# Fewer banks for own projections, one more for tiles, and the norm work in other places of the order

### What does this kernel compute?

```python
h = rmsnorm(x, norm_g)
p = jnp.einsum('btd,dn->btn', h, w_in)
(a_b, a_c, a_u, a_z, r_q, r_k, r_v, r_z, c_glu, c_z,
 m_q, m_k, m_v, m_o, m_z, m_i, m_f, g_all) = jnp.split(p, _split_points(), axis=-1)
conv_a, new_buf_a = causal_dwconv(a_c * a_u, buf_a, conv_a_w)
o_a = jax.nn.silu(a_z) * (a_b * conv_a)
...
ret, new_s_ret = retention_chunked(rq, rk, heads(r_v, RET_HEADS), s_ret)
o_r = jax.nn.silu(r_z) * head_norm(ret, ret_gn_g).astype(dt)
...
conv_c, new_buf_c = causal_dwconv(glu_v * jax.nn.sigmoid(glu_g), buf_c, conv_c_w)
conv_c = conv_c + conv_c_b.astype(dt)
o_c = jax.nn.silu(c_z) * jax.nn.silu(layernorm(conv_c, ln_c_g, ln_c_b))
...
o_m = jax.nn.silu(m_z) * head_norm(hm, ml_gn_g).astype(dt)
proj = jnp.einsum('btnw,nwd->btnd', branches, w_br)
gates = jax.nn.sigmoid(g_all.reshape(bsz, T, N_BRANCH, D_MODEL))
y = jnp.einsum('btd,de->bte', jnp.sum(gates * proj, axis=2), w_out)
return x + y, states        # and a last rmsnorm on x + y
```

### Which lines change?

The u banks go from 4 to 3 and the t banks from 2 to 3. In the plan, the sum of squares of the own tokens is cut into rms0 (first 4 of 8 matmuls, before tile (0, 0)) and rms (the others, after it), and the drains of the first two units (raw) follow it; h comes after tile (0, 2) instead of after the own unit and drain that follow that tile. The small gate weights (wi) are prepared before the first pair's weights are scaled. The first weights come in one transfer, behind both halves of the own tokens, where they came in two, each behind a half. In the last pair, the step w and the LayerNorm steps are moved later and apart. The result is scaled and stored in two parts and not in three. All arithmetic is otherwise the same.

```diff
@@ -51,11 +51,11 @@
 NE = 60
 
 RING, PAIR_SLOTS = 8, 4
-BANKS = 4
+BANKS, T_BANKS = 3, 3
 PRODS = 4
 WARM = 17
 HALVES = (slice(0, KD // 2), slice(KD // 2, KD))
-Y_PARTS = (slice(0, 4), slice(4, 6), slice(6, 8))
+Y_PARTS = (slice(0, 4), slice(4, 8))
 BRANCHES = (0, 3, 2, 1)
 GATE_ORDER = [n * KD + j for n in BRANCHES for j in range(KD)]
 
@@ -137,7 +137,7 @@
 
     def attention(g):
 
-        a = [[("w",)]] if g == "m" else []
+        a = [[], [("w",)]] if g == "m" else []
         a += [[("at", g, x)] for x in ("kt", "vt", "kts", "vts", "sc", "scs")]
         b = [[]] + [[("at", g, x, i)] for i in (0, 2) for x in ("num", "nums")] + [[]]
         norms = [("pre", g, x) for x in (("den", "gate", "stat", "aggr") if g == "m" else ("stat", "aggr"))]
@@ -154,17 +154,20 @@
     def own_kv(p, i):
         unit(PAIRS[p][0] + "kv"[i], PAIRS[p][1], pair_items[p][i])
 
-    plan.extend([("hx",), ("xsq",), ("scale", 0), ("scale", 1), ("wi",)])
+    plan.extend([("hx",), ("xsq",), ("wi",), ("scale", 0), ("scale", 1)])
     pair_split(0)
     own_kv(0, 0)
-    plan.extend([("xp", 0), ("rms",)])
     own_kv(0, 1)
-    plan.extend([("raw", 0), ("raw", 1), ("xp", 1)])
+    plan.extend([("xp", 0), ("rms0",), ("xp", 1)])
     for p in range(len(PAIRS)):
         for j in range(PT):
             plan.append(("tile", p, j))
             if p != 1 or j > 1:
                 plan.append(("evac", p, j))
+            if (p, j) == (0, 0):
+                plan.extend([("rms",), ("raw", 0), ("raw", 1)])
+            if (p, j) == (0, 2):
+                plan.append(("h",))
             if p == 0:
                 if j + 2 < PT:
                     plan.append(("xp", j + 2))
@@ -177,8 +180,6 @@
                 elif j < 3:
                     own_kv(1, j - 1)
                     plan.append(("raw", j + 1))
-                    if j == 2:
-                        plan.append(("h",))
                 elif j < PT - 1:
                     own_unit()
                 if j == 4:
@@ -201,8 +202,9 @@
                 if p == LAST_PAIR["m"]:
                     attn_q.extend(attention("m")[0])
                 elif p == len(PAIRS) - 1:
-                    conv_q.extend([[], [("turn", "k"), ("add1",)], [], [], [("ln1",)], [], [("add2",)], [], [("ln2",)], [], [], [("ln3",)],
-                                   [("xres",)]])
+                    conv_q.extend([[], [("turn", "k")]] + [[]] * 9)
+                    conv_q.extend([[("add1",)], [], [], [("ln1",)], [], [], [("add2",)], [], [], [], [("ln2",)], [], [],
+                                   [("ln3",)], [("xres",)]])
             if PAIRS[p][0] == "m" and j == 1:
                 plan.append(("ncol", p))
             if j == 2 and p + 1 < len(PAIRS):
@@ -500,7 +502,7 @@
         assert ext_at + 4 * KD * N <= ext_end
 
         u_bank = [ctx.enter_context(nc.psum_tensor(f"u_bank{i}", [P, 512], F32)) for i in range(BANKS)]
-        t_bank = [ctx.enter_context(nc.psum_tensor(f"t_bank{i}", [P, 512], F32)) for i in range(2)]
+        t_bank = [ctx.enter_context(nc.psum_tensor(f"t_bank{i}", [P, 512], F32)) for i in range(T_BANKS)]
         x_bank = [ctx.enter_context(nc.psum_tensor(f"x_bank{i}", [P, 512], F32)) for i in range(2)]
 
         x_in = [sem(f"x_in{i}") for i in range(2)]
@@ -510,7 +512,7 @@
         gain_set, rope_in, gate_in, hist_in = sem("gain_set"), sem("rope_in"), sem("gate_in"), sem("hist_in")
         tables_in = sem("tables_in")
         xres_in = sem("xres_in")
-        ready, ones_set, first_half = sem("ready"), sem("ones_set"), sem("first_half")
+        ready, ones_set = sem("ready"), sem("ones_set")
         scaled_by_pool, scaled_by_dve = sem("scaled_by_pool"), sem("scaled_by_dve")
         pool_own, squares_added = sem("pool_own"), sem("squares_added")
         prior_high = sem("prior_high")
@@ -620,12 +622,9 @@
             def whole(dst, src, landed):
                 sp.dma_start(dst[tuple(slice(None) for _ in dst.shape)], src).then_inc(landed, 16)
 
-            (_, n), slot = ITEMS[fresh[0]]
             for i, ks in enumerate(HALVES):
                 sp.dma_start(x_own[:, ks], xown[:, ks]).then_inc(x_in[i], 16)
-                cs = slice(4 * P * i, 4 * P * i + 4 * P)
-                sp.dma_start(w_raw[:, slot, ks].rearrange("p k c -> p (k c)"),
-                             wa[n][:, cs]).then_inc((first_half, w_in[slot])[i], 16)
+            load(fresh[0])
             load(fresh[1])
             prior(0)
             prior(1)
@@ -655,10 +654,9 @@
                     sp.wait_ge(hist_out, 32)
                     sp.dma_start(x_res[:, :, :], xown[:, :, own]).then_inc(xres_in, 16)
 
-            for i in (0, 2):
-                dve_did(sp, ("finish",), i + 1)
-                sp.dma_start(y[:, Y_PARTS[i]], yt[:, Y_PARTS[i]]).then_inc(y_out, 16)
-            sp.wait_ge(y_out, 48)
+            dve_did(sp, ("finish",))
+            sp.dma_start(y[:, Y_PARTS[0]], yt[:, Y_PARTS[0]]).then_inc(y_out, 16)
+            sp.wait_ge(y_out, 32)
 
         @block.gpsimd
         def _(pool):
@@ -771,8 +769,7 @@
                 if u >= BANKS:
 
                     drained(pe, u - BANKS)
-                if u:
-                    pe.wait_ge(w_in[slot], 16 * USE[it])
+                pe.wait_ge(w_in[slot], 16 * USE[it])
                 if kind == "br":
                     once(("o", i[0]), dve_did, o_last[i[0]])
                 elif (kind, i) in RAW_OWN:
@@ -789,7 +786,6 @@
                     else:
                         if u == 0 and k in (0, KD // 2):
                             dve_did(pe, ("hx",), 2 if k else 1)
-                            pe.wait_ge(*((w_in[slot], 16) if k else (first_half, 16)))
                         x = (hx if (kind, i) in RAW_OWN else hf)[:, k, TW - w:TW]
                     mm = pe.matmul(u_bank[u % BANKS][:, 0:w], w_raw[:, slot, sub * blocks + k], x, start=(k == 0),
                                    stop=(k == blocks - 1))
@@ -799,10 +795,10 @@
                 p, j = s[1:]
                 t = p * PT + j
                 hi, lo = w_high(p), w_lo[p % 2]
-                if t >= 2:
-
-                    pe.wait_ge(k_stored, t - 1)
-                out = t_bank[t % 2]
+                if t >= T_BANKS:
+
+                    pe.wait_ge(k_stored, t - T_BANKS + 1)
+                out = t_bank[t % T_BANKS]
                 c_hi, c_lo = (GW, 2 * P + 8) if p == 0 else (2 * P, 2 * P)
 
                 def high(k):
@@ -855,11 +851,15 @@
                     mm = small(xb(s)[:, j:j + 1], p_sum[:, j], ones[:, 0:1])
                 mm.then_inc(x_pe, 1)
 
-            def rms(s):
+            def rms0(s):
                 act_did(pe, ("xsq",))
                 pe.wait_ge(ready, 1)
-                for k in range(KD):
-                    mm = small(xb(s)[:, 0:TW], ones[:, :], x_sq[:, k], k == 0, k == KD - 1)
+                for k in range(KD // 2):
+                    small(xb(("rms",))[:, 0:TW], ones[:, :], x_sq[:, k], k == 0, False)
+
+            def rms(s):
+                for k in range(KD // 2, KD):
+                    mm = small(xb(s)[:, 0:TW], ones[:, :], x_sq[:, k], False, k == KD - 1)
                 mm.then_inc(x_pe, 1)
 
             def ifo(s):
@@ -1224,8 +1224,6 @@
             def scale(s):
                 i = s[1]
                 slot = ITEMS[PAIR_ITEMS[0][i]][1]
-                if i == 0:
-                    dve.wait_ge(first_half, 16)
                 dve.wait_ge(w_in[slot], 16)
                 TT(w_sc[0][:, :, half(i)], w_raw[:, slot], ng[:, :].unsqueeze(2).to_broadcast([P, KD, P]),
                    ALU.mult).then_inc(scaled_by_dve, 1)
...
```

More of the change, by code:

```diff
@@ L302 @@
              "rtok": 1, "ext": 1, "pre": 1, "norm2": 1, "ln1": 1, "ln2": 1, "ln3": 1,
-             "a_out": 1, "ncol": 1, "vscale": 1, "finish": 3}
+             "a_out": 1, "ncol": 1, "vscale": 1, "finish": 2}
 def act_parts(step):
@@ L323, in count_parts @@
     for s in PLAN:
-        if s[0] in ("load", "unit", "raw", "scale", "split", "tile", "evac", "add1", "add2"):
+        if s[0] in ("load", "unit", "raw", "scale", "split", "tile", "evac", "add1", "add2", "rms0"):
             continue
@@ L997, in _ @@
                 small(x_bank[1][:, 0:P], ones[:, :], ones[:, :])
-            walk({"unit": unit, "tile": tile, "rms": rms, "rtok": rtok_, "ifo": ifo, "ift": ift, "g2": g2, "g3": g3, "g4": g4,
+            walk({"unit": unit, "tile": tile, "rms0": rms0, "rms": rms, "rtok": rtok_, "ifo": ifo, "ift": ift, "g2": g2, "g3": g3, "g4": g4,
                   "w": w, "state": state, "at": attend, "ln1": ln1, "ln2": ln2, "ysum": ysum})
@@ L1092, in evac @@
                     dve_did(act, ("g5",))
-                b = t_bank[t % 2]
+                b = t_bank[t % T_BANKS]
                 scale = vs[:, int(g == "r"), j, h:h + 1] if p else 1.0
@@ L1264, in raw @@
                 dve.wait_ge(unit_done, u + 1)
-                TT(mats[UNITS[u][0]][:, UNITS[u][1]], u_bank[u][:, 0:N], rbc[:, own], ALU.mult).then_inc(unit_by_dve, 1)
```

(3 more changed lines are left out.)

### What does the profiler show before the change?

The page is one execution under the profiler, slowest core; times in us unless marked ns, Lnnn a source line. Parts: engine busy times, 40 slices in busy tenths (PEclk is TensorE's granted clock), DMA queues, the critical chain, the costliest instruction groups (busy, mean ns, idle before and its releaser), DMA issues.

```text
span 445.9 us, 9040 instructions; the slowest of 8 cores (443.8 to 445.9 us)
## 1 busy us (share of the span) xinstructions
PE 428.1 (96%) x3681; PEld 422.1 (95%) x3681; DVE 191.4 (43%) x588; ACT 127.4 (29%) x304; POOL 76.5 (17%) x82
## 2 busy tenths in 40 slices
PE   7979999999999999999999999999599999999994
PEld 7979999999999999999999999999599999999994
DVE  5887436334931701424684354258630243111213
ACT  2755134142211311311631241212352131111132
POOL 0599500003111003003000300003100000111320
PEclk9999999999999999999999999999899999999998
DMA  7997432334543343245224312734018689999941
GB/s 215 323 328 276 128 102 94 111 128 102 145 152 110 120 147 136 97 126 159 95 96 128 137 69 94 210 118 96 6 35 257 208 282 304 268 296 296 287 134 49
DMA packets 22928, 72.05 MB, mean 162 GB/s; under 512 B 3784, under 2 KB 5320, under 8 KB 22888
## 3 DMA queue, kind: packets, MB, share of 16 engines
q1 hardware_dynamic: 22120, 70.13, 50.4%
q0 software_dynamic: 480, 1.19, 0.8%
q10 hardware_dynamic: 288, 0.17, 0.1%
HBM read 69.74 MB, written 1.73 MB: 160 GB/s over the span
## 4 chain that ended last, share of the span: by engine, by line
PE 86%; DVE 7%; DMA 3%; ACT 1%; SPq 1%; issue 1%; DVEq 0%; ACTq 0%
PE u_bank L794 47%; PE t_bank L809 10%; PE t_bank L815 10%; PE t_bank L812 10%; PE x_bank L849 7%; DMA p_raw<-in_xp 3%; DVE p_lo L1254 1%; PE x_bank L942 1%; DVE hf L1268 1%; DVE rt L1604 0%; DVE k_st L1334 0%; DVE rope_tmp L1325 0%; PE x_bank L869 0%; DVE yt L1631 0%; DVE stat L1592 0%
## 5 line engine op out<-in xcount | busy, mean ns | idle before, releaser
L794 PE MATMUL u_bank<-hf,w_raw 128*128 128x132 f32 (+2 forms) x1472 | 181.3, 278 | 3.7 <-DVEq L1215 3.7
L794 PEld LDWEIGHTS u_bank<-hf,w_raw 128*128 128x128 f32 x1472 | 174.1, 189 | 4.9 <-issue 4.8
L812 PE MATMUL t_bank<-w_lo,p_hi 128*128 128x256 f32 x448 | 117.0, 279 | 0.0
L812 PEld LDWEIGHTS t_bank<-w_lo,p_hi 128*128 128x128 f32 x448 | 81.5, 190 | 0.0
L809 PE MATMUL t_bank<-w_hi,p_hi 128*128 128x256 f32 (+1 forms) x280 | 74.0, 293 | 0.0
L815 PE MATMUL t_bank<-w_hi,p_lo 128*128 128x256 f32 (+1 forms) x280 | 70.8, 281 | 0.0
L809 PEld LDWEIGHTS t_bank<-w_hi,p_hi 128*128 128x128 f32 x280 | 50.3, 191 | 0.3 <-issue 0.2
L815 PEld LDWEIGHTS t_bank<-w_hi,p_lo 128*128 128x128 f32 x280 | 50.0, 190 | 0.1
L678 POOL TENSOR_TENSOR w_sc<-w_raw,ng 128x1024 f32<-128x1024 f32 x14 | 28.3, 2049 | 127.1 <-DMA w_raw<-in_wa 123.5
L809 PE MATMUL t_bank<-w_hi_packed,p_hi 128*128 128x256 f32 x168 | 48.5, 289 | 0.0
L815 PE MATMUL t_bank<-w_hi_packed,p_lo 128*128 128x256 f32 x168 | 46.6, 277 | 0.0
(11 more groups left out here) (299 smaller groups left out, 457.8 us busy)
## 6 DMA issues: line engine op xcount, KB each, us to landing
w_raw<-in_wa SPq DMA_DIRECT2D x63, 512.0 KB, 4.0
w_raw<-in_wg SPq DMA_DIRECT2D x32, 512.0 KB, 5.2
w_raw<-in_wb SPq DMA_DIRECT2D x16, 512.0 KB, 5.2
w_raw<-in_wo SPq DMA_DIRECT2D x8, 512.0 KB, 5.2
p_raw<-in_xp SPq DMA_DIRECT2D x7, 512.0 KB, 16.0
x_own<-in_xown SPq DMA_DIRECT2D x2, 326.0 KB, 5.6
x_res<-in_xown SPq DMA_DIRECT2D x1, 528.0 KB, 6.7
s_smp<-in_st SPq DMA_DIRECT2D x1, 516.0 KB
```

What stands on the lines that cost most here:

```text
L794: mm = pe.matmul(u_bank[u % BANKS][:, 0:w], w_raw[:, slot, sub * blocks + k], x, start=(k == 0), stop=(k == blocks - 1))
L812: pe.matmul(out[:, 0:2 * P], p_hi[:, j, k], lo[:, k], start=False, stop=False)
```

### What were the times without the change?

| what | value |
|---|---|
| time, median of 2 runs | 448.66 us (447.1 to 450.21) |
| the profiled execution's own time | 447.7 us |
| its span on the slowest core | 445.9 us |
| spans of the 8 cores | 443.8 to 445.9 us |
| PE busy | 428.1 us, 96% of the span |
| DVE, ACT, POOL busy | 191.4, 127.4, 76.5 us |
| PE idle, longest waits | 4.7, 3.7 and 1.7 us |
| granted TensorE clock, the slowest core's mean | 0.992 of full |
| HBM read | 69.74 MB |

### Faster or slower?

The kernel now needs 2.3% less time.

The changed kernel takes 439.74 us in its profiled execution, where the kernel before took 447.7. Over all undisturbed runs the ratio is 0.9769, with a 95% interval of 0.9728 to 0.981. Applied to the 448.66 us of before, that is 438.3 us (436.5 to 440.1), a scaled number and not a measured time: the undisturbed runs of the changed kernel took 439.7 to 441.1 us, and those of the kernel before mostly 449.6 to 450.9.

The account below looks back on a forecast made before the run. TensorE was taken as the bound, at 96% of the span, so time changes by its idle stretches. The terms -2.6 - 4.7 - 1.7 + 1.0 = -8.0 took 448.66 to 440.7 us, range 437.0 to 445.5.

Parts of the forecast that it names:

- the early gain: At the start, the first unit reading hf, after a 3.67 us wait, begins near 31.5 us: 2.6 us gained, net.
- the charge for the banks: Three own banks in place of four: 1 us set against occasional longer VectorE bursts or ScalarE table loads.
- largest term: After the head-norm transposes, the LayerNorm variance step's whole 4.66 us wait for its PSUM bank goes: -4.7 us.
- The half-rate clock behind the wait: Behind the variance-step wait, granted clock 0.91 against 1.00; closing the gap gives back about 1.7 us more.
- the third tile bank: In the plan after, it lets the 2.8 us tile behind the head-norm transposes run; the whole wait there goes.
- the way to end slower: Projection stage: with three banks the drains bind, 0.3 us in each of 32 groups, 9.6 us, giving about 450.6 us.
- The tail in two parts: At the kernel's end, the tail with two output parts is even.

### Why was the prediction right, and where it was not?

**The direction and the time: right, a little short.** 440.7 us was forecast, in a range of 437.0 to 445.5. The profiled executions took 447.7 and 439.74 us, 8.0 apart, which is the sum that was forecast; over all undisturbed runs the ratio is 0.9769 (0.9728 to 0.981), which on 448.66 is 438.3. That the terms added up so well is partly luck, as two of them were off: the early gain and the charge for the banks. The forecast gave 0.58 to staying within 2% and 0.38 to more; the ratio is 2.3% faster, but its interval reaches to 1.9%, so the runs do not settle which it was.

**The main cause is the place of the LayerNorm steps, and the forecast had it as its largest term.** In the last pair of tiles, PE stood 4.66 us before the matmul for the LayerNorm's variance, since that step needed a small PSUM bank that VectorE had not yet emptied of the head-norm transposes. VectorE in the kernel before, core 1, where the transposes start at 313.25; the last line is that emptying:

```profile
314.43 0.29 DVE L1618 TENSOR_TENSOR o_a<-ca,abz 128x128 f32<-128x128 f32 x1 [1.76 <-ACT abz L1079]
...
317.60 1.14 DVE L1548 SCALAR_TENSOR_TENSOR mq<-x_bank,vc,mz 128x132 f32<-128x132 f32 x4
```

It begins 4.35 us behind the transposes: VectorE had waited 1.76 us for ScalarE, which was busy with the LayerNorm's square (0.75 us from 311.52) and a table load (1.28 us from 312.43), and then had the drains of two tiles ahead. In the changed kernel it begins at 312.72, 1.52 us behind them:

```profile
312.72 1.14 DVE L1546 SCALAR_TENSOR_TENSOR mq<-x_bank,vc,mz 128x132 f32<-128x132 f32 x4
```

With only the LayerNorm steps moved, in the kernel before, and in runs whose cores had mean clocks of 0.94 to 0.97, that wait was gone and the time fell from 465.86 to 459.78 us, by 6.1 (ratio 0.9854, interval 0.9792 to 0.9916). In the changed kernel the stretch from the head-norm transposes to those of the keys is 6.4 to 7.7 us shorter on every core. What stood there is two things: the step itself, which was put right behind the transposes whose drain it needed, and a late VectorE. With only the variance step moved away, and the first half of the LayerNorm left, the next tile waited 2.62 us for its bank instead, and the ratio was 0.9943.

**The half-rate clock behind the wait: right on the core it was read from, 1.5 to 2.8 us over the eight.** An estimated 1.7 us was to come back. In the kernel before, the granted clock fell behind the wait; on core 0 it was still 0.50, the 1.2 GHz level, from 317 to 323 us (start:end, length, busy times, granted clock, DMA):

```profile
317.00:319.00 2.00, 1.90 (x8) 1.90 (x9) 0.48 (x1) 0.40 (x1) 0.00 (x0) 0.50 0.00 0
319.00:321.00 2.00, 2.00 (x11) 2.00 (x10) 1.93 (x4) 0.00 (x0) 0.00 (x0) 0.50 0.00 0
321.00:323.00 2.00, 2.00 (x11) 2.00 (x11) 0.78 (x3) 0.00 (x0) 0.00 (x0) 0.50 0.00 0
323.00:325.00 2.00, 2.00 (x19) 2.00 (x18) 0.85 (x4) 1.62 (x6) 0.00 (x0) 0.98 0.01 4
```

11 matmuls are counted in 2 us there, and 19 near the full clock. The stretch from one group of transposes to the next took 10.36 us on core 1 before and takes 3.72 after: 6.64, of which 4.66 are the wait and 0.27 the step that moved away, which leaves 1.7. On core 0 the same sum is 11.40 - 3.72 - 4.63 - 0.27 = 2.8, and on core 7 it is 1.5. The Trainium skill, "TensorE: Matmul & The Clock Gate", section "What's actually happening", has these two levels, with 1.2 GHz after idleness; the rows agree.

**The early gain: mis-sized.** The step that failed was "2.6 us gained, net", from hf, the normed own tokens, being written sooner on VectorE. It was read from the slowest core alone. There the first unit on hf started 2.4 us sooner after the change (34.09 to 31.70 on core 1), but on the other seven cores it moved by -1.1 to +0.5, with a median over all eight of -0.5. Two things were missed. First, seven of the eight cores had waited only 1.5 us in the kernel before; the 3.67 was one core's, where VectorE's write of hf took 3.17 us instead of 1.60, having started just behind a GpSimd instruction (30.71 against 30.63 us). Second, VectorE is late in the new order. PE itself ended the tile ahead of that unit at 30.5 to 31.2 us, no later than the 31.2 of the forecast, and then waited 1.0 us on every core, as hf came at 31.3 to 32.0 instead of 31.3. With hf alone moved, in the kernel before, the unit started at 30.41 to 30.69 on the cores at the full clock, with no wait, and about 1 us ahead of the changed kernel (31.47 to 32.20). Of the other early edits, the split sums cost that: with the sum of squares of the own tokens in one piece ahead of the first tile again, and the rest as changed, it started at 30.34 on the one core at the full clock. What all edits but the LayerNorm order and the banks bring together was 1.2 us (from 459.78 to 458.57 us, medians of four runs each), and hf alone moved brought about 1 us (ratio 0.9976). In the profiled pair more of it counts, because the time is that of the slowest core and before the change that was core 1: with 2.4 us more it would end at 440.0 and not 437.6, against 438.0 for the slowest now (an estimate from the spans). That is the other piece of luck in the 8.0.

**VectorE is late through GpSimd and the split sums together.** GpSimd's sums of the earlier chunks' squares run at the same time as VectorE's last addition into k_st, which in the changed kernel took 1.15 to 1.41 us on core 0 instead of 0.29 (the addition of 1.41 us starts at 25.03, two of GpSimd's take from 25.02 to 28.18). In the changed kernel with GpSimd held back until hf was written it took 0.29 and 0.30, hf started at 27.96 us instead of 30.03, and the unit at 30.80 with no wait, all on core 0. But GpSimd alone does not make the difference between the orders: with hf alone moved, the same three additions took 0.60, 1.42 and 0.98 us on core 0, and hf started at 28.71, in time; with the sums in one piece they took 0.61 to 0.64. Taking either away removes the wait, so what they cost together is shown, and how it divides is not. The Trainium skill, "SBUF — State Buffer", sections "Who interferes with whom" and "Summary: rules for kernel authors", says that a VectorE instruction with two SBUF inputs contends with a GpSimd instruction that reads SBUF, and that whoever is second waits for the other's whole instruction. These rows agree: both inputs of the addition lie in SBUF, while the drains beside it that read PSUM kept their 0.21 to 0.29 us.

**The banks: the cost was charged too high, and their use was misread.** 1.0 us was set against three own banks, and the third tile bank was given a part in the gain. No wait for an own bank stands in PE's list after the change; the only candidate is a gap of about 0.2 us near 359 us. So the way to end slower, with drains that bind in each of 32 groups, did not come; its 9.6 us on top of 440.7 would have been 450.3 and not 450.6. With four own and two tile banks put back, PE's waits were the same to 0.6 us and the ratio was 0.9832 (0.9772 to 0.9893). With two tile banks a tile waited only where the first half of the LayerNorm had stayed, 2.62 us; that a third bank removes this was not run.

**The tail in two parts is even, as forecast.** From PE's sum behind the last unit to the end it took 7.08 us before (438.82 to 445.9) and 7.09 after (430.91 to 438.0).

**Left open.** The kernel before took 449.6 to 450.9 us in eight of ten runs, 453.07 in one, and only 447.1 in one and 447.7 in the profiled execution. So the ratio stands for some 10.4 us (0.0231 of 450.2), and the traces account for the 8.0 of the profiled pair; the other 2.4 are not explained. A longer stretch at half rate or more cores with the 3.67 us wait would do it, but no trace of the slower ones was taken.

### What carries over to other kernels?

In an engine that works strictly in order, a small step should not stand right behind the one whose buffer it reuses: put a tile of other work between them, and look at what the draining engine has queued ahead of that drain. Price a wait of TensorE with the half-rate stretch behind it, which here added 1.5 to 2.8 us to 4.66. And read a wait on all cores before counting it: the slowest core's 3.67 us was 1.5 on the seven others.

### What did the runs show of the hardware?

- Equal programs on eight cores did not meet the same contention (kernel before, core 1 and core 0): where hf started just after a GpSimd instruction (30.71 against 30.63 us) it took 3.17 us, where it started ahead of the next one (30.47 against 30.79) it took 1.60. Where VectorE got in first, GpSimd's instruction took longer instead: that addition of 128 elements took 1.60 us, and the same one took 0.46 two times just before.
- The clock did not fall each time PE waited this long. Behind the 3.67 us wait of the kernel before, the unit (16 matmul instructions) took 2.04 us, as on the cores that had waited 1.5 us. Behind a wait of 3.59 us in the kernel before with the LayerNorm steps alone moved, on its core 1, it took 3.54.
- In the experiments the granted clock stood for long stretches at 0.81, between 0.50 and 1.00, on some cores and not on others, with PE 100% busy. These are the windows of the changed kernel with four own and two tile banks, core 3 (the 0.88 is the mean of a window that began at the full clock):

```profile
340.00:357.00 17.00, 17.00 (x148) 16.01 (x148) 5.67 (x14) 7.86 (x18) 0.00 (x0) 1.00 0.67 203
360.00:374.00 14.00, 14.00 (x106) 14.00 (x105) 6.25 (x32) 3.99 (x7) 0.55 (x1) 0.81 0.90 263
380.00:400.00 20.00, 20.00 (x161) 20.00 (x161) 2.29 (x8) 1.96 (x7) 2.77 (x6) 0.88 0.88 269
```

In such a stretch units follow each other at 2.16 us (359.65 to 361.81) instead of 1.80. A saving in waits on VectorE can shrink there: with hf alone moved, core 6, at 0.93 up to 33 us, came to its first unit on hf at 31.90 with no wait, 1.5 us behind core 0.
